# A two-layer hybrid decoder step: paired heads alternate, norms in the sample chunk, eight mask buffers, state updates after the centring, expert down weights issued from ScalarE

## What was changed

Three things change in the recurrences and one in the experts.

1. In `go` and `nd` the two heads that share a bank's columns and write its two partition halves alternate, product by product, in every chunk.
2. In the sample chunk eight mask buffers take the place of two: `gvm` in `zT` and the used `mv`, `mvm` in the used `gr` and `mup`. VectorE makes all eight masks behind each other, then divides the chunk before, then updates the GLA state. The products `gn`, `cqn` and `ckn` with their Squares, logarithms, exponentials and VectorE's GLA and latent scaling move into the sample chunk, ahead of `nd`.
3. The banks of the mLSTM state products are copied out by ScalarE (`mut`), and VectorE updates C and n after the centring. SyncE's attention weights wait for the last state product only. `tailN` moves behind the queries, the rotation of `kro` into chunk 2.
4. The down weights of experts 2 to 15 are issued by ScalarE in `y_out`, after its copies and ahead of the store.

```diff
-        vm = zT[:, 2:4, 0:512]
+        gvm = [zT[:, 2, 0:512], zT[:, 3, 0:512], mv[:, 0, 0:512], mv[:, 1, 0:512]]
+        mvm = [gr[:, 0, 0:512], gr[:, 1, 0:512], mup[:, 0, 0:512], mup[:, 1, 0:512]]
+        mut = mqw.rearrange("p a b t -> p (a b t)")[:, 0:2048].rearrange("p (a n) -> p a n", a=4)
...
-                    for hd in range(GH):
-                        r = slice(64 * (hd % 2), 64 * (hd % 2) + 64)
-                        o = b[r, (hd // 2) * n:(hd // 2) * n + n]
-                        mm(o, gtok[0:n, hd * GV:(hd + 1) * GV], am[0:n, hd * n:(hd + 1) * n], start=True, stop=False)
+                    for j in range(2):
+                        def pair(lhs, rhs, w0, w1, start, stop):
+                            for a in range(2):
+                                i = mm(b[64 * a:64 * a + 64, j * n + w0:j * n + w1], lhs(2 * j + a), rhs(2 * j + a), start=start, stop=stop)
+                            return i
+
+                        pair(lambda hd: gtok[0:n, hd * GV:(hd + 1) * GV], lambda hd: am[0:n, hd * n:(hd + 1) * n], 0, n, True, False)
                         if smp:
                             for s in range(NSEQ):
-                                i = mm(o[:, s * TS:(s + 1) * TS], sgs[:, s, :], qm[:, hd, TP + s * TS:TP + (s + 1) * TS],
-                                       start=False, stop=(s == NSEQ - 1))
+                                i = pair(lambda hd: sgs[:, s, :], lambda hd: qm[:, hd, TP + s * TS:TP + (s + 1) * TS],
+                                         s * TS, (s + 1) * TS, False, s == NSEQ - 1)
...
+                    if smp:
+                        wait("gla_sq", l + 1)
+                        # gn: 4 products;  wait("latents_squared", l + 1);  cqn: 4;  ckn: 2
...
-                            b = group(("mu_c", l, j), "D")
+                            b = group(("mu_c", l, j), "A")
...
+                    if smp:                                    # ScalarE, after its copy of go
+                        act.drain()
+                        f_(qm[:, 0:2, :], og, ACT.Square).then_inc(S("gla_sq"), 1)
+                        act.wait_ge(S("ml_state"), (NCH + 1) * l + NCH)
+                        f_(cq_sq, cq, ACT.Square)
+                        sig(f_(ckv_sq, ckv, ACT.Square), "latents_squared")
+                        # eight log_of (gn x4, cqn x2, ckn x2), drain
+                        sig(f_(gv, gv, ACT.Exp, scale=-0.5), "gla_root")
+                        f_(cq_root, cq_root, ACT.Exp, scale=-0.5)
+                        sig(f_(ckv_root, ckv_root, ACT.Exp, scale=-0.5), "latents_root")
                     copy(("nd", l, c), nd[:, :, :, cs], ...)
...
+                for j in range(2):
+                    for x, nm in enumerate(("mu_c", "mu_n")):
+                        copy((nm, l, j), mut[:, 2 * j + x, :], bank((nm, l, j)))
+                act.drain().then_inc(S("ml_updates"), 1)
...
                         copy(("dn", l, e, x), yt[:, e % 2, x * 512:(x + 1) * 512], bank(("dn", l, e, x)))
+                    if e + 2 < E:
+                        act.dma_start(wdn[:, e % 2, :, :], I["moe_w_down"][l, e + 2].rearrange("(k p) d -> p k d", p=P)).then_inc(S(f"wdn{e % 2}"), 16)
                     act.drain().then_inc(S("y_copied"), 1)
...
+                dve.wait_ge(S("ml_updates"), l + 1)            # VectorE, after ml_centred
                 for j in range(2):
+                    wl = wpb[:, j, TP + TS - 1:T:TS].unsqueeze(2).to_broadcast([P, NSEQ, 2 * DH])
+                    tt(cns[:, j, :, :], cns[:, j, :, :], wl, ALU.mult)
+                dve.drain()
+                for j in range(2):
+                    for x in range(2):
+                        cv = cns[:, j, :, x * DH:(x + 1) * DH]
+                        tt(cv, cv, mut[:, 2 * j + x, :].rearrange("p (s v) -> p s v", s=NSEQ), ALU.add)
+                sig("ml_state")
...
-                sp.wait_ge(S("gla_state"), (NCH + 1) * (l + 1))
-                sp.wait_ge(S("ml_state"), (NCH + 1) * (l + 1))
+                sp.wait_ge(filled, index[("mu_n", l, 1)] + 1)
...
-                    if e >= 2:
-                        sp.wait_ge(filled, index[("dn", l, e - 2, 1)] + 1)
-                    ld(wdn[:, e % 2, :, :], I["moe_w_down"][l, e].rearrange("(k p) d -> p k d", p=P), f"wdn{e % 2}")
+                    if e < 2:
+                        ld(wdn[:, e % 2, :, :], I["moe_w_down"][l, e].rearrange("(k p) d -> p k d", p=P), f"wdn{e % 2}")
```

More of the change, by code:

```diff
@@ L595, in _ @@
                     done(i)
+                    if smp:
+                        wait("gla_sq", l + 1)
+                        for j in range(2):
+                            for h in range(2):
+                                b = group(("gn", l, j, h), "A")
+                                done(mm(b[:, 0:HALF], block, qm[:, j, SH[h]], start=True, stop=True))
+                        wait("latents_squared", l + 1)
+                        for h in range(2):
+                            b = group(("cqn", l, h), "A")
+                            for k in range(2):
+                                i = mm(b[:, 0:HALF], ones, cq_sq[:, k, SH[h]], start=(k == 0), stop=(k == 1))
+                            done(i)
+                        for h in range(2):
+                            b = group(("ckn", l, h), "A")
+                            done(mm(b[:, 0:HALF], ones, ckv_sq[:, SH[h]], start=True, stop=True))
                     if len(late) > 1:
@@ L624, in _ @@
                                 wait("ml_vmask", MH * l + hd + 1)
[L625 to L627 removed]
+                                i = mm(b[64 * a:64 * a + 64, 0:512], kws[0:n, hd, :], mvm[hd][0:n], start=True, stop=True)
                             done(i)
[L629 removed]
+                            b = group(("mu_n", l, j), "A")
                             for a in range(2):
@@ L639, in _ @@
                         done(i)
[L641 to L645, removed]
                 wait("ml_h", l + 1)
@@ L650, in _ @@
                         done(mm(b[:, 0:HALF], block, nd[:, 0, j, SH[h]], start=True, stop=True))
[L652 to L665, removed]
                 wait("ml_hsq", l + 1)
@@ L684, in _ @@
                     query(m)
+                wait("n_tails", l + 1)
+                b = group(("tailN", l), "A")
+                for j in range(2):
+                    i = tr(b[0:NSEQ + 1, j * P:(j + 1) * P], tail[:, j, NTAIL:], P)
+                done(i)
                 for j in range(4):
@@ L1245, in _ @@
                 act.drain().then_inc(S("qra_ready"), 1)
+                key = ("tailN", l)
+                full(act, key)
+                f_(vecrows[64:64 + NSEQ + 1, :], bank(key)[0:NSEQ + 1, 0:P], ACT.Copy)
+                rel(f_(vecrows[96:96 + NSEQ + 1, :], bank(key)[0:NSEQ + 1, P:2 * P], ACT.Copy), key, "A")
                 for j in range(4):
@@ L1636, in _ @@
                     seqm = cst("seqmask", NS).unsqueeze(2).to_broadcast([NS, NSEQ, DH])
-                    if c:
+                    if c == 2:
+                        dve.wait_ge(S("pages_table_loaded"), 16 * ROWS_PAGE)
+                        ts_(idx, ptab, float(ROWS_PAGE), cst("rowrem")[:, l:l + 1], ALU.mult, ALU.add)
+                        sig("rows_to_gather")
+                        tt(kro[64:96, :], small[ROPE:2 * ROPE, :], cst("sin")[ROPE:2 * ROPE, :], ALU.mult)
+                        tt(small[64:96, :], small[0:ROPE, :], cst("cos")[0:ROPE, :], ALU.mult)
+                        dve.drain()
+                        tt(kro[64:96, :], kro[64:96, :], small[64:96, :], ALU.add)
+                        sig("key_rotated")
+                    if c and not smp:
                         divide(c - 1)
```

103 lines of the change are left out of this document (38 added, 65 removed).

## The computation

```python
# mixer_block: one projection, three head groups, one output projection
(cq, ckv, kr, gq, gk, gv, ga, gr, mu, mv, mi, mf, mo) = split(h @ w_in)
q = rms_norm(cq, mla_q_norm) @ mla_w_uq;  c_kv = rms_norm(ckv, mla_kv_norm);  k_rope = rope(kr)
o_mla = attention over latents (prompt: causal; sample: paged cache of 2048 keys and the new rows)
# GLA, 4 heads, state S (32 x 64) per head, per chunk:
o = intra(A, v) + (q * exp(b)) @ S;   S = exp(bl) * S + k'.T @ v
o_gla = rms_norm(o, gla_norm) * silu(gr)                       # norm over the 64 columns of a head
# mLSTM, 4 heads, state C (64 x 64), n (64), m per head, per chunk:
num = wp * (q @ C) + W @ v;  den = wp * (q @ n) + rowsum(W);  hc = num / max(|den|, exp(-m))
C = wl * C + k'.T @ v;   n = wl * n + sum(k')
o_ml = head_norm(hc * sigmoid(mo)) * ml_norm + ml_skip * uc    # mean and variance over a head
y = concat(o_mla, o_gla, o_ml) @ w_out
x = layer_norm(ALPHA * x + y);  x = layer_norm(ALPHA * x + moe(x))
# moe: 16 experts, grouped top 2; expert e: (silu(x Wg[e]) * (x Wu[e])) @ Wd[e], F = 256, D = 1024
```

## Where the time went without the edit

| | us |
|---|---|
| median of 3 runs (lowest, highest) | 1747.1 (1745.91, 1748.03) |
| the profiled execution | 1743.46 |
| its span, first to last instruction | 1741.7 |
| PE busy, matmuls | 1457.3 (84%) |
| PEld busy, weight loads | 961.2 (55%) |
| DVE busy | 710.7 (41%) |
| ACT busy | 422.0 (24%) |
| POOL busy | 125.3 (7%) |
| mean granted clock of TensorE | 0.88 |

### One profiled run, no edit

How to read it: one execution, slowest core, us unless ns; L and a number is a source line. 1 busy time by engine, 2 the same in 40 slices (tenths; PEclk the granted TensorE clock), 3 DMA queues, 4 the chain that set the end, 5 groups by cost and what they waited for, 6 DMA issues and landing times.

```text
span 1741.7 us, 20012 instructions
## 1 busy us (share of the span) xinstructions
PE 1457.3 (84%) x7841; PEld 961.2 (55%) x7841; DVE 710.7 (41%) x1407; ACT 422.0 (24%) x947; POOL 125.3 (7%) x157
## 2 busy tenths in 40 slices
PE   2999997799889869999099999869988996999950
PEld 2767765566657834444077676546665783444420
DVE  3542463566412432323545246356642243322217
ACT  2221211444410311212133111044432030212110
POOL 1000001210100010000210000111010001000002
PEclk8999985889989779999599899578998986999985
DMA  8310103020342139999332010123032313999935
GB/s 273 72 49 25 38 25 57 28 103 2 122 126 69 56 121 333 343 340 296 126 67 61 25 37 25 20 38 130 2 121 77 117 56 134 307 336 342 293 109 166
DMA packets 191022, 220.67 MB, mean 127 GB/s; under 512 B 48024, under 2 KB 164200, under 8 KB 188744
## 3 DMA queue, kind: packets, MB, share of 16 engines
q1 hardware_dynamic: 173832, 152.16, 29.1%
q0 software_dynamic: 12336, 49.82, 8.1%
q10 hardware_dynamic: 4752, 17.30, 2.5%
HBM read 187.39 MB, written 31.83 MB: 126 GB/s over the span
## 4 chain that ended last, share of the span: by engine, by line
PE 69%; DMA 12%; DVE 8%; issue 3%; ACT 2%; DVEq 2%; SPq 2%; ACTq 0%; POOLq 0%; PEldq 0%
PE ps L479 14%; DMA over<-in_moe_w_up 10%; PE ps L450 9%; PE ps L999 8%; PE ps L904 8%; PE ps L1015 3%; PE ps L757 3%; PE ps L680 2%; PE ps L801 2%; SPq L2181 2%; PE ps L857 2%; PE ps L824 2%; PE ps L612 2%; PE ps L934 2%; DMA y_rows<-over 1%
## 5 line engine op out<-in xcount | busy, mean ns | idle before, releaser
L1080 ACT ACTIVATE over<-ps 128x512 f32<-128x512 f32 (+10 forms) x378 | 179.7, 502 | 500.2 <-PE ps L479 158.3
L479 PE MATMUL ps<-xT,wslot 128*128 128x296 f32 x960 | 256.5, 426 | 0.0
L999 PE MATMUL ps<-over 128*128 128x512 f32 x512 | 232.0, 607 | 23.5 <-DMA over<-in_moe_w_up 22.0
L450 PE MATMUL ps<-const,over 128*128 128x128 f32 (+5 forms) x1196 | 182.8, 292 | 56.7 <-DMA over<-x_rows,fetch 10.3
L479 PEld LDWEIGHTS ps<-xT,wslot 128*128 128x128 f32 x960 | 186.3, 197 | 58.7 <-issue 7.0
L450 PEld LDWEIGHTS ps<-const,over 128*128 128x128 f32 (+5 forms) x1196 | 141.6, 144 | 109.0 <-issue 48.7
L999 PEld LDWEIGHTS ps<-over 128*128 128x128 f32 x512 | 96.3, 193 | 139.9 <-issue 112.2
L1448 DVE COPY over<-ps 128x512 f32<-128x512 f32 (+6 forms) x172 | 87.9, 524 | 124.3 <-PE ps L479 67.2
L2006 DVE TENSOR_SCALAR over<-over 128x256 f32<-128x256 f32 x33 | 9.7, 294 | 284.1 <-ACT over L1391 258.2
L1015 PE MATMUL ps<-over 128*128 128x512 f32 x256 | 115.3, 593 | 1.2 <-DVE over L1448 1.2
L450 PE MATMUL ps<-const,zT 128*128 128x128 f32 x192 | 31.5, 318 | 51.4 <-ACTq L1100 46.3
(11 more groups left out here) (372 smaller groups left out, 1897.0 us busy)
## 6 DMA issues: line engine op xcount, KB each, us to landing
over<-in_moe_w_gate SPq DMA_DIRECT2D x33, 1024.0 KB, 9.8
over<-in_moe_w_up SPq DMA_DIRECT2D x33, 1024.0 KB, 12.2
over<-in_moe_w_down SPq DMA_DIRECT2D x33, 1024.0 KB, 5.9
y_rows<-over ACTq DMA_DIRECT2D x33, 512.0 KB, 7.3
wslot<-in_w_in SPq DMA_DIRECT2D x30, 512.0 KB, 4.0
y_rows<-over SPq DMA_DIRECT2D x1, 4608.0 KB, 13.5
wslot<-in_w_out SPq DMA_DIRECT2D x8, 512.0 KB, 3.8
over<-in_w_out SPq DMA_DIRECT2D x8, 512.0 KB, 6.1
```

The lines of the kernel that those rows point to most:

```text
L450: return nc.tensor.transpose(out, in_, ident[0:n, 0:n])
L479: i = mm(b[:, 0:HALF], wslot[:, u % NSLOT, k, :], xT[:, k, SH[h]], start=(k == 0), stop=(k == KD - 1))
L999: i = mm(b, xgT[:, e % 2, k, :], wgu[:, e % 2, k, :], start=(k == 0), stop=(k == KD - 1))
L1080: rel(f_(dst, src, ACT.Copy), key, "A")
```

## Forecast, written ahead of the run

Bound by TensorE's matmuls and the load of the experts' up weights. Sample chunk and norms 65, plain chunks 5, down weights 20: 90 us off 1743.46 gives 1653.5, median 1657; range 1640 to 1692.

## Timing with the edit

Faster: a run takes 5.5% less time than it did.

The changed kernel takes 1651.7 us (median of 4 runs, 1650.7 to 1653.5) against 1747.6 us of the kernel before (4 runs, 1745.9 to 1752.6): ratio 0.9452, 95% interval 0.9431 to 0.9473. It is faster, by 95.9 us where 90 were forecast, and the forecast of 1657 is 5 us too high. The profiled execution takes 1652.33 us, its span is 1650.6 us; between the two profiled executions the gain is 91.1 us.

A forecast was written before the change was run, and what follows sets the result against it.

The forecast's parts named there:

- The sample chunk: Recurrences, GLA outputs to stage barrier: reordered masks, norms and updates plus pairing end 33 us earlier per layer (24 to 38).
- the 33: Per-layer gain in us from GLA outputs to the barrier in the recurrences: barrier at 287.5 against 320.4 in layer 0.
- Paired heads: GLA outputs and mLSTM numerators: alternating two heads halves them, 5.4 to 2.7 and 17.6 to 8.8 us at low clock.
- Rival B: Recurrences: paired heads' products do not run side by side; 64 us gained in all, 1683 us; chance 0.10.
- The plain chunks: Recurrences outside the sample chunk: pairing saves a head's lead-in and tail, 0.3 us per chunk, 5 us (0 to 8).
- Down weights: Experts: gate and up loads no longer queue behind a down-product wait; 10 us per layer, 20 in all (0 to 26).
- Rival A: Experts: the DMA engines are the bound, so moving down weights gains 0; 70 us gained, 1677 us; chance 0.20.
- the dry microsecond: Experts: after an issue, a microsecond at 221 GB/s and share 0.57, read as an empty load queue; none expected after.
- Rival C: Experts: ScalarE waits for its own y stores, decisive from 23 us landing; up to 1778 us; chance 0.06.
- The sum: Whole kernel: 65 + 5 + 20 = 90 us off the profiled 1743.46 gives 1653.5; median 3.6 above, 1657.

The follow-up runs named there:

- SyncE's new order: Changed kernel, but all down weights stay on SyncE's queue, each issued one expert later behind the next expert's gate and up loads: 1649.3 us, ratio 0.9447.
- The last version: Changed kernel plus GpSimd's early barrier report, second pair's state products after the variance products, SyncE's new order, 32 unused products before the barrier: 1637.3 us, ratio 0.9397.

## Looking back

### Why the prediction was right, step by step

**The sample chunk** went as worked out. Times from the start of the GLA outputs (layer 0, 248.1 in the prediction, 245.95 in the trace after):

| step | predicted | measured |
|---|---|---|
| GLA outputs end | 2.7 | 2.6 |
| GLA norm sums begin | 4.3 | 4.3 |
| latents' sums begin | 8.6 | 8.1 |
| numerators begin | 11.8 | 11.2 |
| state products begin | 18.4 | 17.7 |
| mean products begin | 24.4 | 24.7 |
| variance products begin | 30.2 | 30.5 |
| last exponential done | 36.2 | 36.0 |
| VectorE done | 39.4 | 39.3 |
| barrier passed | 39.4 | 41.8 |

Only the last line differs. GpSimd was said to end "at about the barrier; 1 to 2 us if late", and the sum took nothing for it; it is 2.5 us late in each layer, and that is the 33 that came out as 30.5. The agreement of the others has some luck in it: the state products were taken at 6 us and ran wholly at the low clock, 7.0, while the sums and the numerators before them took 0.7 us less than said.

**Paired heads**: numerators under 9 us, GLA outputs halved, as forecast. Rival B would have cost 26 us; undoing the pairs cost 31.6. *The Trainium skill's rule in "TensorE: Matmul & The Clock Gate", section "Part 3: Packing small matmuls — row/col tiling", that a weight load overlaps products in flight only where its row group differs, would by itself have made rival B true. With the same rows and different column halves the paired products take 37 ns per record, against 69 with the pairs undone; the measurement decides against the rule here.* The plain chunks were over-sized: 0.45 us per full period, more than the 0.3 taken, but from the first to the last GLA state product the eight chunks give only 1.0 us in layer 0 (94.8 to 93.8) and 1.7 in layer 1 (96.3 to 94.6), 2.7 where 5 were forecast. One late period went from 12.42 to 14.11 us, since the granted clock now falls within it, in a window (length, busy, clock, DMA share, GB/s) that was at the high clock before:

```profile
219.60:223.00 3.40, 3.40 (x8) 0.50 0.02 5
```

**Down weights**: 24 us in the traces, 26.4 and 25.4 by the runs, where 20 were taken with a bound of 26. The twelve periods fell from 12.35 to 11.48 us each, with SyncE's new order to 11.40, so almost the whole gap closed. Rival A, that the DMA engines were full, falls: they moved 331 GB/s at a share of 1.00, and 361 to 363 at 1.02 to 1.03 with the better order, so a share of 1.00 did not mean full, and the dry microsecond was the row to go by. Cut into single microseconds, the twelve periods have a share under 0.7 in 6 of 148 before and in 10 of 150 with the down weights undone, but in 1 of 137 after the change and 1 of 136 with SyncE's new order: fewer, if not none as forecast. *The Trainium skill's "Issuing engines are not separate DMA queues", in "DMA: Bandwidth & Descriptors", that the DMAs of all issuing engines run on the same 16 engines, holds: one queue in the right order does as well as two. My reading of it, that the term would then be 0, was wrong, for the gain was never the second queue's.*

**Rival C** never came near: the y stores, now behind the down weights, land in a median of 9.3 us against 7.3, and it would decide from 23 on.

```profile
y_rows<-over ACTq DMA_DIRECT2D x33, 512.0 KB, 9.3
```

**The sum** came out closer than its terms. From one profiled execution to the other the gain is 91.1 us for 90: the sample chunk and norms 61 for 65, the plain chunks 2.7 for 5, the down weights 24 for 20, and 3.4 in stages for which the sum had no gain. That the errors cancel is luck. The other 4.3 us by which 1657 is too high are not the kernel's: the forecast let the median lie 3.6 us above the profiled execution, as before the change, and now it lies 0.7 below it.

### What to carry to other kernels

Where a load queue waits for two things in turn, issue first what becomes free first: the order in one queue was worth as much as a second queue. Small products into different halves of TensorE's columns (here the two partition halves of a bank) can go side by side if they alternate in program order; here that halved their time. A gain at a stage's end is not yet a gain in time: look whether the stage behind it runs at a lower clock afterwards.

### What was not expected of the hardware

Time saved in one stage can be lost in the next to TensorE's clock. Ending the wait 2.6 us earlier gave nothing (granted clock 0.95 to 0.87 in the queries). With 7.4 us of products in the wait whose result nobody uses, the queries ran at 2.4 GHz throughout (1.0), and so did a stretch that begins 30 us later, where 0.58 had been; the median fell by 7 us. Whether the filling or the shift in time did that to the later stretch is open. *The Trainium skill says in "TensorE: Matmul & The Clock Gate", section "Part 1: The HAM clock gate (the "warmup" mystery)", that the low clock is the resting state and activity releases it; the queries behind the filled wait agree.* The last version is 14 us faster than the changed kernel by the medians (about 10 by the ratios), about half of it by this filling.
